# A decoder layer on one core: the output product of seven tiles as seven block products

**Profiler page.** One profiled execution on the slowest core, in us unless ns is written; L12 is line 12 of the kernel. 1 busy time (PEld: TensorE's weight loads), 2 busy tenths in 40 slices (PEclk: granted clock), 3 DMA queues, 4 the chain that ended last, 5 costly groups with the idle time before them and its releaser, 6 DMA issues.

```text
span 971.9 us, 24291 instructions
## 1 busy us (share of the span) xinstructions
PE 941.3 (97%) x10428; PEld 708.6 (73%) x10428; DVE 609.0 (63%) x1051; ACT 430.6 (44%) x835; POOL 366.4 (38%) x456
## 2 busy tenths in 40 slices
PE   3999999999999999999999999999999999999997
PEld 3866888766886588766886588857886677857783
DVE  6988886358753774448753675537754576447654
ACT  7966465333552354432642343433643334414423
POOL 1464440376006630267005640268004650067200
PEclk9999999999999999999999999999999999999999
DMA  9900531001310113001310104001220104001101
GB/s 336 383 18 5 183 96 65 1 14 54 69 42 2 44 35 99 1 1 45 79 54 2 44 24 109 2 1 46 66 66 2 45 23 88 1 1 46 66 7 44
DMA packets 41548, 56.08 MB, mean 58 GB/s; under 512 B 27808, under 2 KB 28633, under 8 KB 41433
## 3 DMA queue, kind: packets, MB, share of 16 engines
q1 hardware_dynamic: 41441, 54.53, 18.2%
HBM read 38.46 MB, written 9.86 MB: 50 GB/s over the span
## 4 chain that ended last, share of the span: by engine, by line
PE 69%; DVE 13%; ACT 8%; DMA 4%; issue 3%; POOL 2%; SPq 1%; DVEq 0%; ACTq 0%; POOLq 0%
PE pj L874 33%; PE op L1161 15%; PE pj L893 8%; DVE A L2234 3%; PE sc L964 2%; DVE xres L2127 2%; DMA h<-xres 1%; ACT xres L1534 1%; PE sc L1205 1%; PE op L1205 1%; ACT w_hi L1505 1%; DMA wo_hi<-in_w_units 1%; PE m L1073 1%; DVE wo_lo L2111 1%; PE pj L926 1%
## 5 line engine op out<-in xcount | busy, mean ns | idle before, releaser
L874 PE MATMUL pj<-h,w_hi 128*128 128x256 f16 (+1 forms) x3456 | 382.3, 264 | 0.5 <-ACT VI L1627 0.3
L874 PEld LDWEIGHTS pj<-h,w_hi 128*128 128x128 f16 x3456 | 308.2, 98 | 50.1 <-issue 9.2
L874 PE MATMUL pj<-h,w_lo 128*128 128x256 f16 (+1 forms) x1728 | 208.1, 263 | 0.0
L874 PEld LDWEIGHTS pj<-h,w_lo 128*128 128x128 f16 x1728 | 157.3, 98 | 17.4
L2234 DVE COPY_PREDICATED A<-cu8w,sc 64x384 f32<-64x384 uint8 (+1 forms) x168 | 74.0, 441 | 34.6 <-PE sc L964 31.3
L715 POOL TENSOR_TENSOR G<-B 128x256 f32<-128x256 f32 x17 | 12.2, 720 | 169.5 <-DVE B L2160 159.0
L2224 DVE COPY A<-sc 64x256 f32<-64x256 f32 x28 | 11.8, 421 | 86.6 <-PE sc L964 86.4
L893 PE MATMUL pj<-w_hi,h 128*128 128x512 f16 (+1 forms) x272 | 63.3, 379 | 0.0
L731 POOL TENSOR_TENSOR G<-G,Q 128x256 f32<-128x256 f32 x17 | 14.1, 828 | 113.9 <-ACT K L1485 96.6
L1161 PE MATMUL op<-wo_hi,m_hi 128*128 128x512 f16 x224 | 53.0, 379 | 0.0
L2452 DVE SCALAR_TENSOR_TENSOR X<-X 128x512 f32<-128x512 f32 x32 | 22.1, 692 | 49.2 <-ACT X L1485 46.8
(11 more groups left out here) (358 smaller groups left out, 1656.3 us busy)
## 6 DMA issues: line engine op xcount, KB each, us to landing
xin<-in_x_prompt SPq DMA_DIRECT2D x16, 512.0 KB, 4.4
wo_hi<-in_w_units SPq DMA_DIRECT2D x16, 512.0 KB, 7.4
xres<-in_x_prompt SPq DMA_DIRECT2D x15, 512.0 KB, 3.6
out_y_prompt<-xres SPq DMA_DIRECT2D x14, 512.0 KB, 2.6
wo_lo<-in_w_units SPq DMA_DIRECT2D x12, 512.0 KB, 7.0
xres<-in_w_out SPq DMA_DIRECT2D x8, 256.0 KB, 3.2
gpost<-in_w_out SPq DMA_DIRECT2D x8, 256.0 KB, 3.0
m_hi<-in_x_prompt SPq DMA_DIRECT2D x1, 512.0 KB, 5.4
```

Source lines behind the costliest of these rows:

```text
L874: m = pe.matmul(b[:, j * T:(j + 1) * T], w[:, k, col + 128 * j:col + 128 * j + 128], h[:, k, :], start=(n == 0 and k == 0), stop=(n == 2 a ...
```

**Old kernel.**

| | before |
|---|---|
| time, median of 3 runs | 974.73 us (973.43 to 975.26) |
| span of the profiled execution | 971.9 us |
| TensorE matmul (PE) busy | 941.3 us, 97% |
| VectorE (DVE) busy | 609.0 us, 63% |
| ScalarE (ACT) busy | 430.6 us, 44% |
| GpSimd (POOL) busy | 366.4 us, 38% |
| moved by DMA | 56.08 MB, mean 58 GB/s |

**Task.**

```python
D_MODEL, SEQ, N_META, DEC_BATCH, DEC_SEQ = 1024, 2048, 16, 8, 4

h = _rmsnorm(x, norm_pre[l])
c = _split_cols(h @ w_in[l])          # 14 column groups of 256, and 16 low-rank columns
...                                   # four mixers of width 256, each with its SiLU gate
mix = jnp.concatenate([o_a, o_b, o_c, o_d], axis=-1)
x = x + _rmsnorm(mix @ w_out[l], norm_post[l])
```

**Patch.** For tiles 1 to 7 the 256 x 1024 by 1024 x 1024 product is split into 2 x 2 blocks (128 x 512 by 512 x 512). Eight block products become seven, P1 to P7: A11 B11, A12 B21, S4 B22, A22 T4, S1 T1, S2 T2, S3 T3, where S and T are sums and differences of blocks of the tile and of `w_out`. The T blocks are computed once, in tiles 1 and 2, from `w_out`, split in f16 parts and stored in device memory with the B blocks and the weights of one projection (`c_q`). For every tile from 2 on, eight units of 1 MB (`c_q`, then the right sides of the seven products) are loaded from device memory into two buffers that lie where the high part of `w_out` was. The S blocks are computed per tile on GpSimd and are split in f16 parts by ScalarE and VectorE into the place of the `c_q` weights. The products are written into two banks; ScalarE copies one of them out four times a tile, and VectorE adds the other to those copies three times a tile. For tile 8's own output product `w_out` is loaded again, 4 MB, in tile 8.

The diff's core (semaphore names are regrouped as well):

```diff
+UNITS = ("c_q", "P1", "P6", "P5", "P7", "P4", "P3", "P2")
+PIECES = dict(P1=("A11", "B11", 0), P6=("S2", "T2", 0), P5=("S1", "T1", 1), P7=("S3", "T3", 0), P4=("A22", "T4", 0),
+              P3=("S4", "B22", 1), P2=("A12", "B21", 1))
+STORED = ("B11", "B12", "B21", "B22", "T1", "T3", "T4", "T2", "c_q")
...
+            def load_blocks(kk):
+
+                if kk == 0:
+                    sp.wait_ge(once["wst"], 16 * 10)
+                    sp.wait_ge(once["ot"], 2)
+                for m in range(2):
+                    if kk:
+                        sp.wait_ge(once["blo"], 2 * kk - 1 + m)
+                    k = kk + 4 * m
+                    sp.dma_start(blocks_in[:, 1024 * m:1024 * m + 1024], a["w_out"][128 * k:128 * k + 128, :]
+                                 ).then_inc(once["wold%d" % m], 16)
+
...
+            def keep_blocks(kk):
+
+                for m in range(2):
+                    sp.wait_ge(once["blo"], 2 * kk + 1 + m)
+                    for q, name in enumerate((("T1", "T3"), ("T4", "T2"))[m]):
+                        sp.dma_start(stored(name)[:, :, kk], blocks_out(kk)[:, m, :, 512 * q:512 * q + 512]
+                                     ).then_inc(once["tst%d" % (kk % 2)], 16)
...
+            def load_unit(t, n):
+
+                if n >= 2:
+                    sp.wait_ge(*(filled(t, "c_q") if n == 2 else at("pp", t - 1, n - 2)))
+                elif t > 2:
+                    sp.wait_ge(*at("pp", t - 2, 6 + n))
+                else:
+                    sp.wait_ge(once["tst%d" % n], 16 * 8)
+                if t == 2 and n == 0:
+                    sp.wait_ge(once["wst"], 16 * 10)
+                name = PIECES[UNITS[n]][1] if n else "c_q"
+                sp.dma_start(ring[n % 2], store[STORED.index(name)]).then_inc(s["rg%d" % (n % 2)], 16)
+
+            def reload_w_out():
+
+                sp.wait_ge(*filled(NT, "vi1"))
+                for q, name in enumerate(("B11", "B12", "B21", "B22")):
+                    k, col = 4 * (q // 2), (0, AT["a_v"])[q % 2]
+                    for n, t in enumerate((w_hi, w_lo)):
+                        sp.dma_start(t[:, k:k + 4, col:col + 512], stored(name)[:, n]).then_inc(once["wl"], 16)
 
             load_x(0, 0)
...
+                if kk < 3:
+                    load_blocks(kk + 1)
             for i in range(2, NT + 1):
-                load_res(i - 1, 0)
+                load_unit(i, 0)
+                load_unit(i, 1)
                 if i < NT:
                     load_x(i + 1, 0)
+                if i > 2:
+                    load_res(i - 1, 1)
+                load_unit(i, 2)
+                load_unit(i, 3)
+                if i == NT:
+                    reload_w_out()
+                load_unit(i, 4)
+                load_unit(i, 5)
+                load_unit(i, 6)
+                load_unit(i, 7)
+                store_y(i - 1, 1)
+                load_res(i - 1, 0)
                 store_y(i - 1, 0)
-                load_res(i - 1, 1)
-                store_y(i - 1, 1)
                 if i < NT and i + 1 >= TURNED:
                     turn_upper(i + 1, 0)
...
+
+            b = [blocks_in[:, 512 * n:512 * n + 512] for n in range(4)]
+            for m in range(2):
+                pool.wait_ge(once["wold%d" % m], 16 * (kk + 5))
+            for out, x, y in ((0, 1, 0), (1, 3, 1), (3, 3, 0), (2, 2, 3)):
+                pool.wait_ge(*own(pool))
...
+            if p == 1 and i + 1 >= TURNED:
...
+            pool.wait_ge(*own(pool))
+            pool.tensor_tensor(S_[:, 0], A2_, B2_, ALU.add).then_inc(*give1(pool, "pool"))
+            pool.tensor_tensor(S_[:, 2], A1, A2_, ALU.subtract).then_inc(*give1(pool, "pool"))
+            pool.wait_ge(*own(pool))
+            pool.tensor_tensor(S_[:, 1], S_[:, 0], A1, ALU.subtract).then_inc(*give1(pool, "pool"))
+            pool.wait_ge(*own(pool))
+            pool.tensor_tensor(S_[:, 3], B1, S_[:, 1], ALU.subtract).then_inc(*give(pool, "sa", i, 2 - p))
 
         def key_product(i, br):
...
+            if name == "c_q" and i >= 2:
+                if 0 in js:
+                    pe.wait_ge(*unit_at(i, 0))
+                held = ring[0].rearrange("p (s k n) -> p s k n", s=2, k=KD)
+                whi, wlo, col = held[:, 0], held[:, 1], 0
             for j in js:
-                for n, (w, h) in enumerate(((w_hi, hi), (w_hi, lo), (w_lo, hi))):
+                for n, (w, h) in enumerate(((whi, hi), (whi, lo), (wlo, hi))):
...
-        def out_product(i, c, n):
-            T, NC, C = dims(i)
-            hi, lo = m_of(i)
-            if n == 0:
+        def left_of(name, kk):
+
...
+            if name[0] == "S":
+                n, col = 2 * int(name[1]) - 2 + kk // 2, AT["c_q"] + 128 * (kk % 2)
+                return [t[:, n, col:col + 128] for t in (w_hi, w_lo)]
+            k, c = {"A11": (kk, 0), "A12": (4 + kk, 0), "A22": (4 + kk, 1)}[name]
+            return [t[:, k, c * CH:c * CH + CH] for t in m_of(1)]
+
+        def piece(i, name):
+
+            n = UNITS.index(name)
+            left, _, bank_n = PIECES[name]
+            pe.wait_ge(*unit_at(i + 1, n))
+            if name == "P1":
+                pe.wait_ge(*at("mlo", i, place(i, "B") + 1))
+                if i == 1:
+                    pe.wait_ge(*at("yo", 0, 1))
+                    pe.wait_ge(*at("hlo", 2, 4))
+                else:
+                    pe.wait_ge(*at("tc", i - 1, 4))
+            elif name == "P6":
+                pe.wait_ge(*at("slo", i, 2))
+                pe.wait_ge(*at("tc", i, 1))
+            elif name == "P5":
+                if i > 1:
+                    pe.wait_ge(*at("ca", i - 1, 3))
+                    pe.wait_ge(*at("nl", i, 2))
+            elif name == "P7":
+                pe.wait_ge(*at("tc", i, 2))
+            elif name == "P4":
+                pe.wait_ge(*at("tc", i, 3))
                 pe.wait_ge(*at("mlo", i, 4))
-                if c == 1:
-                    pe.wait_ge(*at("yo", i, 1))
-                elif i + 1 < TURNED:
-                    pe.wait_ge(*at("hlo", i + 1, 4))
-                else:
-                    pe.wait_ge(*at("yo", i - 1, 2))
-            for p, (x, w) in enumerate(((hi, wo_hi), (hi, wo_lo), (lo, wo_hi))):
-                for k in range(KD):
...
+            elif name == "P3":
+                pe.wait_ge(*at("ca", i, 1))
+            else:
+                pe.wait_ge(*at("ca", i, 2))
+            w = unit_view(n)
+            first_of_bank = name in ("P1", "P5", "P2")
+            out = op[:, 512 * bank_n:512 * bank_n + 512]
+            for q, (x, v) in enumerate(((0, 0), (0, 1), (1, 0))):
+                for kk in range(4):
...
                 proj(i, "c_q", (0,))
                 proj(i, "c_q", (1,))
-                out_product(i - 1, 0, 0)
+                piece(i - 1, "P1")
+                proj(i, "d_v", (0,))
                 scores(i, 0, 2)
-                out_product(i - 1, 0, 1)
+                piece(i - 1, "P6")
+                proj(i, "d_v", (1,))
                 scores(i, 0, LAST)
-                proj(i, "d_v", (0,))
-                proj(i, "d_v", (1,))
+                piece(i - 1, "P5")
+                piece(i - 1, "P7")
                 transpose_keys(i, 0)
-                out_product(i - 1, 1, 0)
-                out_product(i - 1, 1, 1)
+                proj(i, "d_z", (0,))
                 attend(i, 0)
                 updates(i, 0)
+                piece(i - 1, "P4")
                 scores(i, 1, 1)
                 recall(i, 0)
+                proj(i, "d_z", (1,))
+                piece(i - 1, "P3")
                 pool_product(i)
-                proj(i, "d_z", (0,))
-                proj(i, "d_z", (1,))
                 scores(i, 1, 2)
+                piece(i - 1, "P2")
...
+            piece(NT - 1, "P6")
             scores(NT, 0, 2)
-            out_product(NT - 1, 0, 1)
             proj(NT, "d_v", (0,))
             values_proj(NT, 1, (1,))
+            piece(NT - 1, "P5")
             scores(NT, 0, LAST)
             proj(NT, "d_z", (0,))
+            piece(NT - 1, "P7")
             proj(NT, "d_v", (1,))
             attend(NT, 0)
             transpose_keys(NT, 0)
             proj(NT, "d_z", (1,))
             scores(NT, 1, 1)
             updates(NT, 0)
...
+        def sums_hi(i, p):
+
+            act.wait_ge(*at("sa", i, 2 - p))
+            if i == 1:
...
+
+        def take(i, n):
+
+            act.wait_ge(*at("pp", i, (1, 2, 4, 5)[n]))
+            if n == 0 and i == 1:
+                act.wait_ge(once["blo"], 8)
+            elif n == 0:
+                act.wait_ge(*at("yo", i - 1, 2))
+            act.activation(Y[n // 2][:, (0, 512, 512, 0)[n]:(512, 1024, 1024, 512)[n]], op[:, 0:512], ACT.Copy
+                           ).then_inc(*give(act, "tc", i, n + 1))
 
         def out_copy(n):
...
+        def sums_lo(i, p):
+
+            dve.wait_ge(*at("shi", i, 2 - p))
+            hi, lo = (t[:, p:KD:2, AT["c_q"]:AT["c_q"] + GW] for t in (w_hi, w_lo))
```

(78 more changed lines are left out.)

264 lines of the change are left out of this document (185 added, 79 removed).

**Predicted.** The prediction took TensorE to bound the kernel, busy 109.73 of 110.00 us in a middle tile. Its sum was 974.7 - 19.9 + 2 + 3 + 6 = 966 us, between 954 and 981, with 0.67 for faster by over 0.2%.

**After the run.** The edit cost 11.8% of the run time.

The changed kernel took 1088.93 us (median of 4 runs, 1087.59 to 1094.02) against 974.17 us before: 1.118 times the time, with a 95% interval of 1.116 to 1.121.

A forecast was written before the change was run, and what follows sets the result against it.

The forecast's parts named there:

- The removed product: Output product, tiles 1 to 7: 12 fewer matmuls of 512 columns a tile save 2.84 us each tile, 19.9 us over seven.
- only the last stretch left TensorE idle: Whole kernel: TensorE has idle time, 6 us, only at the end, so removed matmul time comes out of the end.
- The stream of 8 MB a tile: Weight loads near the path: about 5 us a 1 MB unit against 6 to 7 us of other work; mostly fits.
- The feared slow end: Units land later than 7 us; TensorE stops about 1.5 us ahead of three pieces each tile: 31 us, giving 986 us.
- The reload of 4 MB in tile 8: Tile 8: reload queued ahead of P7's unit, 13 us or more together against some 6.5 us of work: 6 us wait.
- The building of the weights' sums and differences: Before tile 2 loads P1's weights: T blocks pass through load, sums, splits and store, a wait of 3 us once.
- The step that failed most: Sums, splits, copies, adds: about 5 us a tile on each of three other engines, off the path; 2 us allowed overall.

**Why the prediction was wrong.**

The cause of the loss: TensorE, which hardly ever stopped, now waits for other engines again and again, because the seven-product form hands work to VectorE, ScalarE and GpSimd in the middle of their lists. Its idle time rose from 30.6 to 129.4 us, and the half-rate clock that went with the stops cost some 38 us more, against 20 us of matmuls saved. With the new work of those three engines left out (building of the weights' sums and differences, block sums of each tile, copies and adds of the products) the changed kernel fell from 1088.9 to 1017.2 us, 71.8 us less. That is the largest part, and a lower bound if it cost anything that in that kernel one norm was made to wait a product longer than it had to (TensorE's waits behind it are 19.5 us). With the loads of the weights from device memory, the stores that they need and tile 8's reload taken out as well, 25.7 us more went, down to 991.5 us. What is left, 37.5 us above the old kernel with as many matmuls (954.0 us), goes with the new order of the products and of the lists and holds the same late norm. TensorE's busy time, for the same 10344 matmuls, tells what the clock has in these three steps: 18.6, 7.3 and 10.5 us.

The terms of the forecast, one by one:

- The removed product, 19.9 us: right in size. The old kernel with 12 output matmuls a tile left out took 954.0 us against 973.6. That only the last stretch left TensorE idle was misread: beside its 6 us, 2.6 us of idle time stood between 780 and 880 us of the old kernel and 20 us ahead of tile 2's pool product. It did not matter for this term.
- The stream of 8 MB a tile, near the path but mostly fitting: right, a megabyte landed in 5.1 us where 5 were forecast, and TensorE's products waited for their units 0.9 us in all ahead of the last stretch (15.1 us over the span, 14.2 from tile 7's pool product on). The feared slow end, units that land too late in every tile, did not come: without these loads the changed kernel was 21.4 us faster, 16.6 of them in the last stretch.
- The reload of 4 MB in tile 8, a wait of 6 us: right mechanism, too small. The product whose weights stand behind it in the queue waited 12.0 us. The issue of the eight transfers alone went from 972.1 to 979.7 us, and the unit behind them landed 10.65 us after that: 18.3 us, where the forecast had 13 or more.
- The building of the weights' sums and differences, 3 us: it was 30.2 us, by the kernel without it. The forecast priced only its last link, the unit that is loaded late, and for that TensorE waited 0.4 us. The chain of load, four dependent differences of 1.3 to 2.1 us, splits and store also stands in the lists of GpSimd and VectorE, ahead of work that tile 2 needs at once: TensorE waited 10.1 us there for a bank that VectorE had still to read, and the wait fell to 1.2 us without the building.
- The step that failed most: "They have 40 us or more to spare in a tile, so only their place in the order can hurt; I allow 2 us over all tiles." The work was about what the forecast had for VectorE and ScalarE, 5 us a tile (71.0 us busy in a middle tile against 65.9, and 48.7 against 45.1), and twice that on GpSimd (53.1 against 42.3). The spare time was there too, but a share of busy time says nothing on how soon an engine answers. In place of 2 us, the kernel was 24.9 us faster without the block sums, and 24.9 without the copies and adds, with the late norm in that kernel too.
- The clock was not in the sum at all. The old kernel kept TensorE at a mean of 0.996 of full clock; the changed one had 0.957, and its matmuls were busy some 38 us longer than at the old rate. A forecast that allows for stops has to allow for that as well.

How a stop comes about: in a middle tile the last product but one ended at 511.1 us; the add that frees its bank stood in VectorE's list behind a residual update, the pool's scaling and a state update, started at 514.1, and TensorE stood for 2.57 us. ScalarE then idled 5.25 us in front of a norm, with a bank that a projection had filled 10 us before next in its list, and TensorE stood for another 2.20 us for that bank. The Trainium skill, "PSUM — Partial Sum Buffer", section "Engine vs sequencer instructions", says that the queues of ScalarE, VectorE and GpSimd are strictly first in, first out. The trace agrees: in the kernel that keeps only the seven products and the new orders, with the late norm, the scaling of a pool product that was ready at 462.0 us began at 466.2, behind an update for which VectorE had idled 4.25 us.

Could better places have saved it? Only a small part, by the moves tried. With the waiting pieces of VectorE and ScalarE moved in tiles 2 to 7 the kernel took 1078.4 us, 10.5 less. The waits that were aimed at went, and others of 14 to 17 us in total each came, one of them behind a residual update that now met the store (3.98 us) and the load (3.54 us) of the single buffer that it shares with the update of the other half.

What stays open: the price of the new order by itself. 37.5 us holds the late norm; less the 19.4 us of waits that the norm made it would be some 18, an estimate that is not borne out: with one update moved, those waits fell to 0.9 us and that kernel took 995.5 us, no less. Open are also how far a second residual buffer and other orders would bring the kernel, and what the stops would cost at full clock; no run kept the stops and changed the clock alone.

**What to carry to other kernels.**

Where one engine is busy 97% of the time, a saving on it is real, but every result that it must now get from another engine in the middle of its list is a possible stop; count those hand-offs, and price each by the response of the other engine at that place of its list, not by its spare time. An update that is moved in such a list takes its buffer, its store and its load along. And work that is done once still has to stand somewhere in in-order lists: here the building cost more than the whole saving.

**What the runs showed of the hardware.**

The clock fell often and for short stretches, close behind stops. Read in slices of 2 us, the granted clock lay below 0.9 in 18 separate stretches of the changed kernel and in 2 of the old one. In one of them, after a stop of 2.57 us and one of 2.20 that ended 5.8 us later, 16 matmuls of 256 columns took 3.33 us (from 520.73 us in the timeline of the changed kernel; the granted clock is 1.00 up to 520.7 and 0.55 from there to 524.0). The same 16 take 1.92 us earlier in that tile, close behind a single stop of 1.58 us:

```profile
505.71 1.92 PE L1045 MATMUL pj<-h,w_hi 128*128 128x256 f16 x16
```

In the kernel with the seven products and the new orders alone, 16 such matmuls took 3.45 us close behind a single stop of 3.09 us, at a granted clock of 0.50 from 470 to 472 us; it had been 1.00 from 460 to 468.4 us, the stop included.

The mean granted clock over the span was 0.957; with the two levels of 1.2 and 2.4 GHz that is (1 - 0.957) x 2 x 1088.4 = 94 us at the lower one, against 8 us before (0.996). Busy time follows it: of kernels with the same 10344 matmuls, the old one with one product less had 922.6 us at 0.997, the one with the new orders alone 933.1 at 0.987, the changed one 959.0 at 0.957.

The Trainium skill, "TensorE: Matmul & The Clock Gate", section "HAM oscillation — how this bites in real kernels", prices such time at half of its length; by that, as an estimate, the 94 us would cost 47 us. The trace has 37.6 us more of busy time, so here it is an upper bound. TensorE was idle in part of the slow time: summed over the slices of 2 us, it was busy for an estimated 68 us of it, and half of that is 34 us.
